# A mixture-of-experts pass of 128 + 64 slots, with the second block's high and low parts side by side in one stationary operand

## The edit

A pass holds 192 slots: a first block of 128 and a second of 64. The first block is computed as before. For the second, the stationary operand of a row tile (`xTb`, `HTb`) has the high parts of the 64 tokens in columns 0 to 63 and their low parts in columns 64 to 127; it is multiplied by `whi` and by `wlo`, 8 matmuls for a unit. The result has the high part's product on partitions 0 to 63 and the low part's on 64 to 127 of the same bank (so low by low is now included). ScalarE copies the upper half down into `fold`, VectorE adds it to the lower half, and bias or slot weight follow in an instruction of their own. The elementwise work of the second block is on 64 partitions, and its two transposes share one bank each. The slot arithmetic divides by 192, and the table allows for 56 passes where it allowed for 48. The diff, cut to its core:

```diff
-    PASS = 2 * P
-
-    NPASS = E + SEQ * TOPK // PASS
+    HB = P // 2
+    PASS = P + HB
+
     GROUP = 4
-    assert NPASS % GROUP == 0
+    NPASS = -(-(E + (SEQ * TOPK - E) // PASS) // GROUP) * GROUP
...
+        xTb = sb("xTb", [P, KT, P], f32r, back)
...
+        HTb = sb("HTb", [P, KT, P], f32r, back)
+        fold = sb("fold", [HB, 2, BANK], f32, back)
...
+        rows_of = lambda blk: HB if blk else P
...
             def x_hi(p, blk):
+                if blk:
+                    act.wait_ge(e_xtp, 4 * p + 4)
+                    A(xTb[:, :, 0:HB], bk[4][:, :].rearrange("p (k s) -> p k s", s=HB), ACT.Copy).then_inc(e_xth, 2)
+                    return
                 for h in range(2):
-                    j = 2 * blk + h
-                    act.wait_ge(e_xtp, 4 * p + j + 1)
-                    A(xTh[:, blk, 4 * h:4 * h + 4, :], bk[4 + h][:, :].rearrange("p (k s) -> p k s", s=P),
+                    act.wait_ge(e_xtp, 4 * p + h + 1)
+                    A(xTh[:, 4 * h:4 * h + 4, :], bk[4 + h][:, :].rearrange("p (k s) -> p k s", s=P),
                       ACT.Copy).then_inc(e_xth, 1)
+
+            def fold_up(p, n, bank, ready, count):
+
+                act.wait_ge(ready, count)
+                act.wait_ge(e_fsum, 6 * p + 6 + n - 1)
+                A(fold[:, n % 2, :], bk[bank][HB:P, :], ACT.Copy).then_inc(e_fold, 1)
...
+                    if nb == 2 and v in (2, 4, 6, 8):
+                        n = v // 2 - 1
+                        fold_up(p, n, 2 * (n % 2) + 1, e_main, 8 * p + 2 * n + 2)
...
             def y_out(p, ch, nb):
                 inc = 3 - nb
-                for blk in range(nb):
-                    act.wait_ge(e_main2, 4 * p + 2 * ch + (blk + 1) * inc)
-                    act.wait_ge(e_w, 2 * p + 2)
-                    act.wait_ge(e_free, p + 1)
-                    A(y_sb[:, blk, BANK * ch:BANK * ch + BANK], bk[2 * ch + blk][:, :], ACT.Copy,
-                      scale=wcur[:, blk:blk + 1]).then_inc(e_y, inc)
+                cols = slice(BANK * ch, BANK * ch + BANK)
+                act.wait_ge(e_main2, 4 * p + 2 * ch + inc)
+                act.wait_ge(e_w, 2 * p + 2)
+                act.wait_ge(e_free, p + 1)
+                A(y_sb[:, 0, cols], bk[2 * ch][:, :], ACT.Copy, scale=wcur[:, 0:1]).then_inc(e_y, inc)
+                if nb == 2:
+                    fold_up(p, 4 + ch, 2 * ch + 1, e_main2, 4 * p + 2 * ch + 2)
+                    act.wait_ge(e_fsum, 6 * p + 6 + 4 + ch + 1)
+                    A(y_sb[0:HB, 1, cols], y_sb[0:HB, 1, cols], ACT.Copy, scale=wcur[0:HB, 1:2]).then_inc(e_y, inc)
...
-            for k in range(2, SEQ // PASS):
+            for k in range(2, (SEQ - 1) // PASS + 1):
...
+            link(V.tensor_single_scalar(sixi, sli, 6, ALU.logical_shift_right))
+            link(V.tensor_single_scalar(remi, sli, HB - 1, ALU.bitwise_and))
+            assert 3 * NPASS * 171 < 1 << 24 and all(n * 171 >> 9 == n // 3 for n in range(3 * NPASS))
+            link(V.tensor_scalar(pasi, sixi, 171.0, None, ALU.mult))
+            link(V.tensor_single_scalar(pasi, pasi, 9, ALU.logical_shift_right))
+            link(V.scalar_tensor_tensor(parti, pasi, -3.0, sixi, ALU.mult, ALU.add))
+            link(V.tensor_scalar(topi, parti, 2.0, None, ALU.is_equal))
+            link(V.scalar_tensor_tensor(blki, pasi, 2.0, topi, ALU.mult, ALU.add))
+            link(V.tensor_scalar(parti, parti, 1.0, float(HB * NBLK), ALU.is_equal, ALU.mult))
             link(V.scalar_tensor_tensor(loci, remi, float(NBLK), blki, ALU.mult, ALU.add))
+            link(V.tensor_tensor(loci, loci, parti, ALU.add))
...
+                    dst = (u_sb if ch % 2 else g_sb)[0:rows_of(blk), blk, :]
+                    if blk == 0:
+                        dve.wait_ge(e_main, 8 * p + at(ch, blk))
+                        dve.wait_ge(e_b1[ch % 2], 32 * p + 16 * (ch // 2 + 1))
+                        V.tensor_tensor(dst, bk[2 * (ch % 2)][:, :], b1s[:, ch % 2, :], ALU.add).then_inc(e_t, inc)
                     else:
-                        dst = u_sb
-                    V.tensor_tensor(dst[:, blk, :], bk[2 * (ch % 2) + blk][:, :], b1s[:, ch % 2, :],
-                                    ALU.add).then_inc(e_t, inc)
-
+                        dve.wait_ge(e_fold, 6 * p + 6 + ch + 1)
+                        V.tensor_tensor(dst, bk[2 * (ch % 2) + 1][0:HB, :], fold[:, ch % 2, :], ALU.add).then_inc(e_fsum, 1)
+                        dve.wait_ge(e_fsum, 6 * p + 6 + ch + 1)
+                        V.tensor_tensor(dst, dst, b1s[0:HB, ch % 2, :], ALU.add).then_inc(e_t, inc)
+                    dve.wait_ge(e_t, 8 * p + at(ch, blk))
+
+                def y_sum(ch):
+
+                    dve.wait_ge(e_free, p + 1)
+                    dve.wait_ge(e_fold, 6 * p + 6 + 4 + ch + 1)
+                    V.tensor_tensor(y_sb[0:HB, 1, BANK * ch:BANK * ch + BANK], bk[2 * ch + 1][0:HB, :],
+                                    fold[:, ch, :], ALU.add).then_inc(e_fsum, 1)
...
-                def products(v, blk, ah, al, ch, k0, end):
+                def products(v, blk, ah, al, ab, ch, k0, end):
 
                     dst = bk[2 * (ch % 2) + blk][:, :]
                     for k in range(KU):
                         cols = slice(BANK * k, BANK * k + BANK)
                         wh, wl = unit_hi(v)[:, cols], unit_lo(v)[:, cols]
-                        mm(dst, ah[:, blk, k0 + k, :], wh, start=k0 + k == 0, stop=False)
-                        mm(dst, ah[:, blk, k0 + k, :], wl, start=False, stop=False)
-                        last = mm(dst, al[:, blk, k0 + k, :], wh, start=False, stop=end and k == KU - 1)
+                        first, done = k0 + k == 0, end and k == KU - 1
+                        if blk:
+                            mm(dst, ab[:, k0 + k, :], wh, start=first, stop=False)
+                            last = mm(dst, ab[:, k0 + k, :], wl, start=False, stop=done)
+                        else:
+                            mm(dst, ah[:, k0 + k, :], wh, start=first, stop=False)
+                            mm(dst, ah[:, k0 + k, :], wl, start=False, stop=False)
+                            last = mm(dst, al[:, k0 + k, :], wh, start=False, stop=done)
                     return last
...
+                            at0 = (4 * i + k) * HB if blk else P * k
+                            last = nc.tensor.transpose(bk[6 + blk][:, at0:at0 + n],
+                                                       u_sb[0:n, blk, P * k:P * k + P], ident[0:n, 0:n])
```

More of the change, by code:

```diff
@@ L158, in decoder_kernel @@
         remi = carve(TT * TOPK, i32)
+        sixi = carve(TT * TOPK, i32)
+        pasi = carve(TT * TOPK, i32)
+        parti = carve(TT * TOPK, i32)
+        topi = carve(TT * TOPK, i32)
         loci = carve(TT * TOPK, i32)
@@ L193, in decoder_kernel @@
         xg = sb("xg", [P, 2, D], f32, back)
[L194 to L197, removed]
+        xTh = sb("xTh", [P, KT, P], f32r, back)
+        xTl = sb("xTl", [P, KT, P], f32r, back)
+        xTb = sb("xTb", [P, KT, P], f32r, back)
+        HTh = sb("HTh", [P, KT, P], f32r, back)
+        HTl = sb("HTl", [P, KT, P], f32r, back)
+        HTb = sb("HTb", [P, KT, P], f32r, back)
+        fold = sb("fold", [HB, 2, BANK], f32, back)
         g_sb = sb("g_sb", [P, 2, BANK], f32, back)
@@ L323, in decoder_kernel @@
         e_y = sem("e_y")
+        e_fold = sem("e_fold")
+        e_fsum = sem("e_fsum")
         e_idx = sem("e_idx")
@@ L342, in decoder_kernel @@
         N_S, N_LD, N_LA, N_CD, N_CA = 5, 11, 10, 4, 2
-        R_MASK, R_WD, R_RANK, R_SLOT, R_PASS = 7, 12, 24, 33, 44
+        R_MASK, R_WD, R_RANK, R_SLOT, R_PASS = 7, 12, 28, 44, 55
         TERMS = 9
@@ L412, in store_h2 @@
             eng.dma_start(h2_d[P * t:P * t + P, :], T[:, 2 + t % 2, :]).then_inc(s_h2d[t % 2], 16)
+        rows_of = lambda blk: HB if blk else P
         def scatter(pool, blk):
-            pool.indirect_dma_start(acc_d, bass.IndirectOffsetOnAxis(ap=idx_s[:, blk:blk + 1], axis=0),
-                                    y_sb[:, blk, :], None, compute_op=ALU.add).then_inc(e_scat, 16)
+            n = rows_of(blk)
+            pool.indirect_dma_start(acc_d, bass.IndirectOffsetOnAxis(ap=idx_s[0:n, blk:blk + 1], axis=0),
+                                    y_sb[0:n, blk, :], None, compute_op=ALU.add).then_inc(e_scat, 16)
         def raw5(p, v):
@@ L684, in gather @@
             def gather(blk):
-                pool.indirect_dma_start(xg[:, blk, :], None, h2_d,
-                                        bass.IndirectOffsetOnAxis(ap=idx_g[:, blk:blk + 1], axis=0))\
+                n = rows_of(blk)
+                pool.indirect_dma_start(xg[0:n, blk, :], None, h2_d,
+                                        bass.IndirectOffsetOnAxis(ap=idx_g[0:n, blk:blk + 1], axis=0))\
                     .then_inc(e_gat, 16)
@@ L1033, in _ @@
             act.sem_inc(e_y, 4)
+            act.sem_inc(e_fold, 6)
             x_hi(0, 0)
@@ L1041, in body @@
                 blocks = range(nb)
+                if nb == 1:
```

(96 more changed lines are left out.)

## The computation

```python
def clamped_swiglu_expert(xb, w1, b1, w2, b2):
    hgu = xb @ w1 + b1                       # (n, 1024) @ (1024, 2048)
    g, u = jnp.split(hgu, 2, axis=-1)
    g = jnp.minimum(g, SWIGLU_LIMIT)
    u = jnp.clip(u, -SWIGLU_LIMIT, SWIGLU_LIMIT)
    return ((u + 1.0) * (g * jax.nn.sigmoid(SWIGLU_ALPHA * g))) @ w2 + b2

def moe_ffn(h, router_w, router_b, w1, b1, w2, b2):
    ...
    top_logits, top_idx = lax.top_k(logits, TOP_K)       # 4 of 32
    top_w = jax.nn.softmax(top_logits, axis=-1)
    ...
    counts = jnp.bincount(flat_e, length=N_EXPERTS)      # 4096 assignments in all
    ...
    y = lax.map(run_block, (x_blocks, block_e)).reshape(n_slots, d)
    y = y * slot_w[:, None].astype(y.dtype)
    out = jnp.zeros((n_tok + 1, d), y.dtype).at[slot_tok].add(y)[:n_tok]
```

## Baseline

| what | before |
|---|---|
| median of 3 runs | 2692.23 us |
| profiled execution, its own time | 2691.3 us |
| its span | 2689.3 us |
| granted TensorE clock, mean over the span | 0.929 |
| TensorE busy | 2372.7 us (88%) |
| TensorE weight loads busy | 1835.1 us (68%) |
| VectorE busy | 1727.6 us (64%) |
| ScalarE busy | 1226.6 us (46%) |
| GpSimd busy | 438.0 us (16%) |
| DRAM traffic | 231 GB/s over the span |

### Profiler output for the unedited kernel

How to read it: one execution, slowest core, us unless ns; L and a number is a source line. 1 busy time by engine, 2 the same in 40 slices (tenths; PEclk the granted TensorE clock), 3 DMA queues, 4 the chain that set the end, 5 groups by cost and what they waited for, 6 DMA issues and landing times.

```text
span 2689.3 us, 33220 instructions
## 1 busy us (share of the span) xinstructions
PE 2372.7 (88%) x10108; PEld 1835.1 (68%) x10109; DVE 1727.6 (64%) x1627; ACT 1226.6 (46%) x1121; POOL 438.0 (16%) x358
## 2 busy tenths in 40 slices
PE   6888787975799989999899999999999989999981
PEld 3654456771587768788688778777877867788870
DVE  4543323543568686766866776787677687766695
ACT  2334322122445464544644654565455464544462
POOL 1000000015112111311111311131112111310122
PEclk8988888965799989999999999999999999999995
DMA  8211330353678797966986886899689698876697
GB/s 265 84 48 63 102 102 28 108 187 146 244 244 287 236 348 252 292 216 215 365 263 216 292 301 209 271 343 305 205 267 331 221 352 267 282 232 226 223 335 277
DMA packets 315613, 621.65 MB, mean 231 GB/s; under 512 B 25863, under 2 KB 37127, under 8 KB 315579
## 3 DMA queue, kind: packets, MB, share of 16 engines
q1 hardware_dynamic: 295978, 562.37, 59.1%
q0 software_dynamic: 17280, 54.61, 9.7%
q10 hardware_dynamic: 2320, 4.21, 0.4%
HBM read 576.38 MB, written 44.75 MB: 231 GB/s over the span
## 4 chain that ended last, share of the span: by engine, by line
PE 69%; DVE 8%; DMA 8%; issue 6%; ACT 5%; POOL 2%; ACTq 1%; SPq 0%; DVEq 0%; POOLq 0%
PE bank L1845 17%; PE bank L1847 17%; PE bank L1846 17%; DMA rawA<-in_expert_w_dram 5%; PE bank L1617 4%; PE bank L1618 4%; PE bank L1619 4%; PE bank L1589 3%; DVE wlo L1460 2%; ACT whi L1000 2%; PE bank L1857 1%; POOL slot_d L680 1%; PE bank L1826 1%; PE bank L1774 1%; DMA rawB<-in_expert_w_dram 1%
## 5 line engine op out<-in xcount | busy, mean ns | idle before, releaser
L1845 PE MATMUL bank<-whi,xTh 128*128 128x512 f32 x1632 | 648.4, 397 | 9.1 <-issue 6.5
L1847 PE MATMUL bank<-whi,xTl 128*128 128x512 f32 x1632 | 647.4, 397 | 0.0
L1846 PE MATMUL bank<-wlo,xTh 128*128 128x512 f32 x1632 | 645.0, 395 | 0.0
L1460 DVE TENSOR_TENSOR wlo<-rawA,whi 128x2048 fp32r<-128x2048 f32 x213 | 487.6, 2290 | 243.7 <-ACT whi L1000 242.8
L1460 DVE TENSOR_TENSOR wlo<-rawB,whi 128x2048 fp32r<-128x2048 f32 x210 | 479.2, 2290 | 229.0 <-ACT whi L1000 228.9
L1000 ACT ACTIVATE whi<-rawA 128x2048 fp32r<-128x2048 f32 x213 | 406.7, 1914 | 306.9 <-PE bank L1847 215.9
L1000 ACT ACTIVATE whi<-rawB 128x2048 fp32r<-128x2048 f32 x210 | 398.3, 1913 | 279.0 <-PE bank L1847 192.6
L1845 PE MATMUL bank<-whi,HTh 128*128 128x512 f32 x816 | 337.8, 414 | 67.3 <-DVE HTl L1528 67.3
L1845 PEld LDWEIGHTS bank<-whi,xTh 128*128 128x128 f32 x1632 | 308.1, 189 | 85.6 <-issue 10.6
L1846 PEld LDWEIGHTS bank<-wlo,xTh 128*128 128x128 f32 x1632 | 307.9, 189 | 72.3
L1847 PEld LDWEIGHTS bank<-whi,xTl 128*128 128x128 f32 x1632 | 307.6, 189 | 71.9
(11 more groups left out here) (250 smaller groups left out, 2503.8 us busy)
## 6 DMA issues: line engine op xcount, KB each, us to landing
rawA<-in_expert_w_dram SPq DMA_DIRECT2D x213, 1024.0 KB, 7.4
rawB<-in_expert_w_dram SPq DMA_DIRECT2D x213, 1024.0 KB, 9.8
b1s<-in_expert_b_dram SPq DMA_DIRECT2D x142, 256.0 KB, 4.7
rawA<-in_w_ada_dram SPq DMA_DIRECT2D x24, 1024.0 KB, 5.5
h_d<-T SPq DMA_DIRECT2D x9, 512.0 KB, 2.9
rawA<-in_w_in_dram SPq DMA_DIRECT2D x8, 512.0 KB, 5.8
rawA<-in_w_out_dram SPq DMA_DIRECT2D x4, 1024.0 KB, 5.3
T<-in_x_dram SPq DMA_DIRECT2D x16, 256.0 KB, 2.9
```

The source lines that it names most:

```text
L1460: V.tensor_tensor(unit_lo(v), (rawA if v % 6 < 3 else rawB)[:, v % 3, :], unit_hi(v).bitcast(f32), ALU.subtract).then_inc(e_lo, 1)
L1845: mm(dst, ah[:, blk, k0 + k, :], wh, start=k0 + k == 0, stop=False)
L1846: mm(dst, ah[:, blk, k0 + k, :], wl, start=False, stop=False)
L1847: last = mm(dst, al[:, blk, k0 + k, :], wh, start=False, stop=end and k == KU - 1)
```

## Expected

It took two-block passes in the expert loop to be bound by TensorE. The sum 102 + 7 - 95 - 18 gave near -5 us, near -35 with the fold hidden; it took -12: 2680 us, range 2610 to 2765.

## On the chip

The kernel now needs 3.8% less time.

The changed kernel took 2590.31 us (median of 4 runs, 2588.6 to 2593.12) against 2689.87 us for the kernel before (4 runs): 99.6 us less. The ratio is 0.9623 with a 95% interval of 0.961 to 0.9636.

A forecast was written before the change was run, and what follows sets the result against it.

The forecast's parts named there:

- The direction: Whole kernel: about 12 us less; chance of faster 0.50, within 0.3% 0.13, slower 0.37.
- The mechanism: Expert loop: a two-block pass, bound by TensorE, falls from 288 to 240 matmuls and from 69.5 to about 60 us.
- the number of tokens per expert: Expert loop: of 13 experts with 129 to 256 tokens, about 10 below 193 save 95 us, 3 above add 102.
- The price of a crossing: Expert loop: an expert with 193 to 256 tokens needs a second pass, 60 + 43.5 - 69.5 = 34 us more.
- the forecast's loss at five: Strongest way to the other side: five experts lie in 193 to 256 tokens, and the time is about 2770 us.
- The fold: Two-block pass, ScalarE and VectorE: new latency in front of the hidden tile, giving back 2 us a pass.
- a one-block pass stays as it is: Expert loop: the change leaves a one-block pass at its 43.6 to 44.3 us.

## Review

### Why the prediction was wrong

The forecast was 2680 us, 12 us less, with a range of 2610 to 2765 us. The measured time, 2590.31 us, lies below it: 99.6 us less. The direction was right, the size was not.

**The main cause of the gain.** TensorE is busy without a gap through a two-block pass, and the change takes 48 of its 288 matmuls away. The pass went from 69.5 us, all of them busy, to 59.0, all of them busy, and there are 16 such passes. With the third matmul put back, and slots, fold and half rows kept, the pass took 70.3 us and the kernel 2753.85 us. With only that matmul left out of the kernel before, the pass took 58.4 us and the kernel 2500.42 us, 186 us less. The forecast took a two-block pass to be bound by TensorE and 9.5 us shorter: a sixth of its 69.5 us (11.6) less 2 us for the fold, the copy and the sum that bring the low part's product down to the high part's. The mechanism held. By the intervals from one pass's first scatter of output rows to the next pass's, those that end in a two-block pass sum to 1095.3 us before and 942.1 us after, 9.6 each. That this is so near 9.5 is partly luck: by the same intervals the matmuls alone took 10.5 us off and the fold gave back 0.8, and most of the rest of both showed in the one-block passes behind.

**The step that failed: the number of tokens per expert.** The forecast guessed ten experts of 129 to 192 tokens, three of 193 to 256 that would need a second pass, and one above 320. There are twelve, one (199 tokens) and none. From 35 passes and 51 blocks followed, as long as no expert is above 384, that 16 experts have at most 128 tokens and that three are above 256, but not how the 13 between spread; that they average 170 was a guess (they average 162), and the sign of the result hung on it. The trace doesn't show the counts, but the reference's own inputs do when they are routed, so this term could have been counted. At the true counts, the forecast's own prices (9.5 us saved by a two-block pass, 34 us added net by an expert that needs a second pass) give 12 x 9.5 = 114 us saved, 3 x 9.5 = 28.5 saved by the three above 256 and 34 added, 108 us less in all and about 2584 us.

**The price of a crossing was right.** The forecast took a second pass to cost one whole one-block pass, 43.5 us. The kernel before with just the capacity of 192 slots took 42.9 us more (2731.80 us) and made one pass more. The changed kernel with three further experts sent into a second, empty pass took 132.9 us more (2723.24 us), 44.3 us each, which is 1.3% slower than the kernel before. That kernel has four crossings, so the forecast's loss at five was a real danger; these inputs have one.

**The fold: right in size, wrong in place.** The forecast gave it 2 us in each of 16 passes as latency ahead of the hidden tile, 32 us. Without any fold (the low part's product of the second block left out) the changed kernel took 2551.41 us, so the fold costs 38.9 us. But with the four folds of the gate and up halves kept and only the output's two left out it took 2555.97 us: 34.3 us sit at the end of the pass. There ScalarE copies, VectorE sums and ScalarE applies the slot weight; in the pass that was looked at the sum comes behind a 2.29 us weight unit in VectorE's queue, ScalarE stands still for 1.62 us, and the weights of the next pass are rounded later. A one-block pass has no slack for that: TensorE waits 1.4 us for `wlo` and 1.6 us for `u_sb` in the one that follows, against 0.2 us for both without the output's fold. Times ten such passes, this is about 28 of the 34.3 us. The other 4.6 us of the 38.9 aren't shown to be the gate and up folds: with and without them the intervals that end in a two-block pass sum to the same 929.8 us. That the ten one-block passes behind a two-block pass would pay was no term of the sum ("a one-block pass stays as it is").

The parts add up: 186.1 less for the matmuls, 42.9 more for the extra pass and 38.9 more for the fold make 104.3 us less, with 99.6 measured. The first term rests on one run, and the 4.7 us between the two sums are not accounted for.

### What to carry to other kernels

When a change trades capacity for work per item, its sign is set by how many items cross the new limit, not by the mean load: count them from the real inputs before anything else, and give the price of one crossing and the number at which the gain is gone (here 44 us each, and three more were too many). Where an engine was busy without a gap through a stage, taking its instructions away paid in full (11.1 us for 48 matmuls at 0.234 us), until the hand-overs that were added at the stage's end reached an engine that the next stage needed at once. A copy, a sum and a scale that went from one engine to another and back cost nearly nothing in the middle of a pass, and most of 38.9 us at its end.

### What the runs showed of the hardware

Half the rows took no less time. The multiplication of the two gates took 693 ns on 128 partitions and 684 ns on 64, by the groups of VectorE by form, while the subtraction for the hidden tile took 684 ns on 512 columns and 410 ns on 256:

```profile
L1586 DVE SCALAR_TENSOR_TENSOR u_sb<-u_sb,g_sb 128x512 f32<-128x512 f32 x72 | 49.9, 693 | 4.7
L1591 DVE TENSOR_TENSOR HTl<-bank,HTh 128x512 fp32r<-128x512 f32 x72 | 49.3, 684 | 8.9 <-ACT HTh L1083 8.8
L1586 DVE SCALAR_TENSOR_TENSOR u_sb<-u_sb,g_sb 64x512 f32<-64x512 f32 x32 | 21.9, 684 | 1.1
...
L1595 DVE TENSOR_TENSOR HTb<-bank,HTb 128x256 fp32r<-128x256 f32 x32 | 13.1, 410 | 0.0
```

The Trainium skill, page "VectorE: DVE Perf Modes", section "Why `tensor_reduce` can't reduce along partition axis", says that the engine streams along the free dimension and that each partition lane is a pipeline of its own; the rows agree (684 against 693 ns). So VectorE's busy time rose, from 44.8 to 47.5 us in a two-block pass, though a quarter of the slots went away: the six sums of the fold came on top, and the half rows saved next to nothing. ScalarE's copies from a bank were alike, 595 ns on 64 partitions and 595 ns on 128:

```profile
L1029 ACT ACTIVATE fold<-bank 64x512 f32<-64x512 f32 x96 | 57.1, 595 | 182.1 <-PE bank L1925 181.8
L1083 ACT ACTIVATE HTh<-bank 128x512 fp32r<-128x512 f32 x72 | 42.9, 595 | 97.6 <-PE bank L1943 97.0
```

Matmuls with a side-by-side operand were issued as far apart as the others. TensorE's timeline of the changed kernel goes from 1160.67 to 1163.48 us for 12 matmuls of the first block and from there to 1165.35 us for 8 of the second (`xTb`), 0.234 us each at a granted clock of 1.00 (2.4 GHz):

```profile
1160.67 0.39 PE L1927 MATMUL bank<-whi,xTh 128*128 128x512 f32 x1
...
1163.48 0.40 PE L1924 MATMUL bank<-whi,xTb 128*128 128x512 f32 x1
1163.71 0.40 PE L1925 MATMUL bank<-wlo,xTb 128*128 128x512 f32 x1
...
1165.35 0.40 PE L1927 MATMUL bank<-whi,xTh 128*128 128x512 f32 x1
```

The Trainium skill, page "TensorE: Matmul & The Clock Gate", section "Wait — 56ns, not 53.3ns?", has 215.7 ns from start to start for back-to-back matmuls of 512 columns at the full clock. The rows here show 234 ns, with a weight load for almost every matmul (266 for 267 in the two-block pass at 1156.8 us), and the measurement decides: 48 matmuls are 11.2 us, and an estimate by the page's figure would be 10.4. What makes the difference isn't shown.
